# A hybrid decoder step on one core: turned token chunks of the first feed-forward pair on three banks, and gate rows multiplied earlier

## The chip, the cores and the metric

The kernel runs on one core of a Trainium2 chip. The metric is device time in microseconds of one execution. The core has TensorE (PE in the profile, with its weight loads listed apart as PEld), VectorE (DVE), ScalarE (ACT), GpSimd (POOL) and SyncE (SP), which starts most of the transfers. Each engine works through its own instructions in order; they wait for one another by semaphores. Matrix products and transposes go into eight PSUM banks of 128 x 512 floats.

## What is computed

One inference step of a decoder layer over 512 prompt tokens and 64 sample tokens (8 sequences of 8). Cut to what matters here:

```python
def decoder_layer(x, c, mix_fn, ...):
    mod = (c @ ada_w_l + ada_b_l)[:, None, :]
    sh1, sc1, g1, sh2, sc2, g2 = jnp.split(mod, 6, axis=-1)
    h = rms_norm(x, ln1_pre_l) * (1 + sc1) + sh1
    mixed, new_state = mix_fn(h @ w_in_l)
    x = x + g1 * rms_norm(mixed @ w_out_l, ln1_post_l)
    h = rms_norm(x, ln2_pre_l) * (1 + sc2) + sh2
    f = jnp.square(jax.nn.relu(h @ w_ff1_l)) @ w_ff2_l
    x = x + g2 * rms_norm(f, ln2_post_l)
    return x, new_state
```

The model width is 1024, the feed-forward width 4096. Everything is 32-bit; each factor of a product is split into a high and a low part, and three products (high x high, high x low, low x high) make one exact enough product.

## The kernel before, in words

The change lies where the mixer's output projection has ended and the feed-forward part begins. The tokens lie in rows (`x_nrm2`, five tiles of up to 128 tokens by 1024 channels); the first feed-forward product wants them with channels on the partitions. So the 1024 channels are turned in eight chunks of 128 (`KC` = 8).

A chunk `kc` goes this way. PE turns it with four transposes into one PSUM bank (`turned_chunk(1, x_nrm2, kc)`, line 955). ScalarE (`turned_hidden(1)`, line 1629) applies scale and shift while it copies it out to `h_raw`, which frees the bank, and then makes the high part, `tok_hi`. VectorE (`split_hidden(1)`, line 2198) makes the low part, `tok_lo` = `h_raw` - `tok_hi`. The 64 sample tokens are turned and split once, ahead of the chunks (`turned_rows`, `stage_rows`).

The weights of the first feed-forward matrix come in 16 pieces of 256 columns; a piece is what the change's title calls a pair (two groups of 128 hidden channels). Each group has two halves of the tokens (256 prompt and 32 sample tokens, 288 columns), so a piece has four units, each of 8 x 3 products. In `hidden_units(0)` (line 1497) the first three units of the first piece run side by side, chunk by chunk: nine products for chunk `kc`, as soon as its high and low parts are there, and then the transposes of chunk `kc + 2`. Chunks 0 and 1 are turned ahead of this loop. The fourth unit and all later pieces follow without this loop. The chunks' banks are given out in `plan_banks` (line 187): even chunks have bank 4, odd ones bank 3. `claim` makes PE wait until the bank's former user has been read out.

Ahead of the chunks PE also spreads the second gate rows (`g2`) over the partitions: `prompt_gate(1, 0)` and `prompt_gate(1, 1)` into banks 5 and 6, `sample_gates(1, ...)` into bank 7, and then runs filler products (`keep_busy(2, 2)`, line 1536). The spread rows stay in these banks until VectorE multiplies them by the second post-norm's weights (`ln_post`) into `gate_p` and `gate_s`, in `gates(1)` (line 2447), which it calls after the second group of hidden channels (line 2537). These rows are read only at the end of the kernel. The weights for it were fetched by GpSimd (line 876) long before. The banks 5, 6 and 7 get their next user in the second feed-forward product (`w2`, banks 3 to 7).

VectorE's order in `split_hidden(1)` is: low part of the sample tokens; low parts of chunks 0 and 1; the second half of the low part of the first weight piece (`split_first_lo(dve, 1)`, line 626); low parts of chunks 2 to 7. The fetch of the third weight piece waits for this split.

Of the kernel before, what the change touches and what calls it, by code (L numbers as in the profile page):

```python
# [17 lines left out]
ALU = mybir.AluOpType  # L18
# [168 lines left out]
def plan_banks():  # L187

    use, count = {}, [0] * 8

    def take(key, bank):
        count[bank] += 1
        use[key] = (bank, count[bank])

    take("cT", 3)
    take("rowsT", 7)
    take(("ada", 1), 0), take(("ada", 5), 1), take(("ada", 3), 2), take(("ada", 7), 2)
    take(("modT", 0, 0), 3), take(("modT", 0, 1), 3)
    for kc in range(KC):
        take(("hT", 0, kc), 4 + (kc if kc < 4 else kc % 2))  # L200
    take(("hTS", 0), 3)
    for i in range(2):
        take(("qi", 2 * i), 6 * i), take(("qi", 2 * i + 1), 6 * i + 1), take(("qiR", i), 2), take(("qiS", i), 2)
    take("kw", 1), take("kiR", 7), take("kiS", 3), take("kiwi", 4)
    take("wiT", 4), take("wiR", 5)
    take("biasrow", 6)
    for t in range(1, NT):
        for h in range(H):
            take(("ix", t, h), (3 if h // 2 % 2 == 0 else 6) + h % 2)
    for bp in range(4):  # L210
        take(("kxT", bp), 5)
        take(("ixS", bp), 6), take(("ixSn", bp), 7)
        if bp == 0:
            take("scS", 3), take("scSn", 4)
    take("hist", 5)
    for kind, i in (("k", 0), ("k", 1), ("q", 0), ("u", 0), ("u", 1), ("q", 1)):
        take((kind, 2 * i), 0), take((kind, 2 * i + 1), 1), take((kind + "R", i), 2), take((kind + "S", i), 2)
    for g in range(NG):
        take(("uo", g), 3 + g % 2)
    for t in range(NT + 1):  # L220
        take(("kout", t), 5 + t % 3)
    for t in range(NT + 1):
        take(("v", t), 3 + t)
    for g in range(NG):
        take(("pm", g), g % 2), take(("pmS", g), 2)
    for n in range(NT * H + 4):
        if n < NT * H:
            take(("lg", n), 3 + n % 2)
        if n >= 5 and n % 2 == 1:
            take(("pv", (n - 5) // 2), 6 + n // 2 % 2)  # L230
        if 2 <= n <= NT * H + 1:
            take(("pT", n - 2), 5 if n % 2 else 2)
        if n >= 2 and n % 4 == 0 and n <= NT * H:
            take(("ada", FILL[n // 2 - 1]), n // 4 % 2)
        if n in MOD_AT:
            take(("modT", 1, MOD_AT.index(n)), (MOD_AT.index(n) + 1) % 2)
    for b in range(DB):
        for c in range(4):
            take(("KT", b, c), (4 * b + c) % 3)
    for bp in range(4):  # L240
        take(("lgS", bp), 3), take(("lgSn", bp), 4)
        take(("pTS", bp), 5), take(("pTSn", bp), 6)
        take(("pvR", bp), 7), take(("pvS", bp), 6)
    take(("gP", 0, 0), 0), take(("gP", 0, 1), 1), take(("gS", 0), 2)
    for nh in range(2):
        for t in range(NT + 1):
            take(("wo", nh, t), LATE_BANK[t] if nh else 3 + t)
    take(("hTS", 1), 3)
    for kc in range(KC):
        take(("hT", 1, kc), 4 - kc % 2)  # L250
    take(("gP", 1, 0), 5), take(("gP", 1, 1), 6), take(("gS", 1), 7)
    for f in range(QF):
        for i in range(4):
            p = 4 * f + i
            if f == 0:
                for u in range(4):
                    take(("w1", 2 * i + u // 2, u % 2), (4 * i + u) % 3)
                continue
            a, b, c = (4, 5, 6) if p % 2 == 0 else (0, 1, 2)
            for product, bank in zip(PRODUCTS, (a, b, a, c, a, c, a)):  # L260
                take((product, p), bank)
        for nh in range(2):
            for t in range(NT + 1):
                take(("w2", f, nh, t), LATE_BANK[t] if nh and f == QF - 1 else 3 + t)
    return use
# [46 lines left out]
def build_program(nc, a, o, spans):  # L312
    ctx = ExitStack()
    with ctx:
# [170 lines left out]
        def full(eng, key):  # L485

            b, n = USE[key]
            eng.wait_ge(bank_full[b], n)
            return psum[b]

        def free(ins, key):

            ins.then_inc(bank_free[USE[key][0]], 1)
# [393 lines left out]
        def _(pe):  # L887
# [67 lines left out]
            def turned_chunk(k, src, kc):  # L955
                out = claim(("hT", k, kc))
                for t in range(NT):
                    last = turn(out[:, 128 * t:128 * t + 128], src[:, t, 128 * kc:128 * kc + 128], 128)
                done(last, ("hT", k, kc))
# [537 lines left out]
            def hidden_units(p):  # L1497

                if p >= 4:
                    for product in PRODUCTS:  # L1500
                        product_steps(product, p)
                    return

                hi, lo, _ = piece("w1", p) if p else parts_of(AT[("w1", 0)])
                units = [(j, x) for j in range(2) for x in range(2)]
                if p == 0:
                    pe.wait_ge(S["hs_lo"], 2)
                    pe.wait_ge(S["first_lo"], 1)
                    outs = [claim(("w1", j, x)) for j, x in units[:3]]
                    for kc in range(KC):  # L1510
                        pe.wait_ge(S["h_hi"], KC + kc + 1)
                        pe.wait_ge(S["h_low"], KC + kc + 1)
                        if kc == 4:
                            low_done(pe, AT[("w1", 0)])
                        for out, (j, x) in zip(outs, units):
                            last = unit_step(out, hi, lo, j, x, kc)
                            if kc == KC - 1:
                                done(last, ("w1", j, x))
                        if kc + 2 < KC:
                            turned_chunk(1, x_nrm2, kc + 2)  # L1520
                    units = units[3:]
                for j, x in units:
                    key = ("w1", 2 * p + j, x)
                    out = claim(key)
                    for kc in range(KC):
                        last = unit_step(out, hi, lo, j, x, kc)
                    done(last, key)
# [7 lines left out]
            evacuated(pe, ("gS", 0))  # L1535
            keep_busy(2, 2)
            pe.wait_ge(S["normed"], 2 * (NT + 1))
            for kc in range(2):
                turned_chunk(1, x_nrm2, kc)
            for f in range(QF):  # L1540
                for i in range(4):
# [540 lines left out]
        def _(dve):  # L2082
# [94 lines left out]
            def weight_sums(p, which):  # L2177
# [3 lines left out]
                for j in which:  # L2181
# [13 lines left out]
                        ins = nc.vector.tensor_tensor(s4, quarter(p, 1, 0), s2, ALU.subtract)  # L2195
                    ins.then_inc(S["summed"], 1)

            def split_hidden(k, chunks=range(KC)):
                if k:
                    dve.wait_ge(S["hs_hi"], 2)  # L2200
                    minus(tok_lo[:, :, :, HP:HN], stage_s[:, :, :].rearrange("p c (x t) -> p c x t", x=2), tok_hi[:, :, :, HP:HN])\
                        .then_inc(S["hs_lo"], 1)
                for kc in chunks:
                    dve.wait_ge(S["h_hi"], k * KC + kc + 1)
                    if k:
                        minus(tok_lo[:, kc, :, 0:HP], h_raw[:, kc, :, 0:HP], tok_hi[:, kc, :, 0:HP]).then_inc(S["h_low"], 1)
                        if kc == 1:
                            split_first_lo(dve, 1).then_inc(lo_ready, 1)
                    else:
                        minus(act_lo[:, kc, :], stage[:, kc % 2, :], act_hi[:, kc, :]).then_inc(S["h_low"], 1)  # L2210
                if k == 0 and chunks[-1] == KC - 1:
                    stage_rows(0)
                    dve.wait_ge(S["hs_hi"], 1)
                    minus(act_s[:, :, TS:2 * TS], stage_s[:, :, :], act_s[:, :, 0:TS]).then_inc(S["hs_lo"], 1)
# [229 lines left out]
                    lo_until(AT[("wo", 0)] + 1)  # L2444


            def gates(k):
                dve.wait_ge(S["gain_in"], 16 * (k + 1))
                for j in range(2):
                    s = slice(512 * j, 512 * j + 512)  # L2450
                    free(nc.vector.tensor_tensor(gate_p[:, s], full(dve, ("gP", k, j))[:, :], ln_post[:, s], ALU.mult), ("gP", k, j))
                    r = slice(TS * j, TS * j + TS)
                    ins = nc.vector.tensor_tensor(gate_s[:, s], full(dve, ("gS", k))[r, :], ln_post[r, s], ALU.mult)
                free(ins, ("gS", k))
                evacuated(dve, ("gP", k, 1))
                evacuated(dve, ("gS", k))

            gates(0)
            def left_means(k):

                x = (NT + 1) * (k // 2)
# [66 lines left out]
            for p in range(4):  # L2528
                for n in (2 * p, 2 * p + 1):
# [4 lines left out]
                    hidden_lo(n)  # L2534
                    if n == 1:
                        lo_until(AT[("w1", p)] + 3)
                        gates(1)
                    elif n == 2:
                        dve.wait_ge(S["h_low"], 2 * KC)
                        dve.wait_ge(S["hs_lo"], 2)  # L2540
# [138 lines left out]
```

## Time and profile before

| | us |
|---|---|
| runs: median of 3 (lowest to highest) | 817.33 (816.64 to 817.47) |
| the profiled execution's own time | 811.95 |
| its span | 810.3 |
| PE busy | 771.1 (95%) |
| PE weight loads busy | 621.1 (77%) |
| VectorE busy | 494.6 (61%) |
| ScalarE busy | 380.3 (47%) |
| GpSimd busy | 113.6 (14%) |

Times in the trace are microseconds from the start of the span. The profiled execution's own time is 1.65 us over its span; the median of the runs, taken without a profile, is 5.4 us above it. The first feed-forward pair's chunks run from about 404 to 424 us, the output projection ends at about 398 us, and the feed-forward part lasts until about 804 us. Busy time is a share over the whole span; what one stretch is worth is read from its own rows.

### The profile page before, as it was taken

What the parts mean: (1) busy time and instruction counts of PE and PEld (TensorE: products, weight loads), DVE (VectorE), ACT (ScalarE), POOL (GpSimd) and SP (SyncE); (2) the same over time, 40 slices, a digit from 0 to 9 for tenths busy, and PEclk for the clock granted to TensorE, in tenths of its full rate; (3) what the DMA queues carried; (4) which work ended last, traced back from release to release, by engine and by line L of the source; (5) the groups of instructions that cost most, each with busy time, mean ns of one, the idle gap of its engine ahead of it and who ended that gap; (6) DMA issues with size and microseconds to landing.
All of it is one profiled execution on the core that took longest, in us unless ns stands there. A gap on an engine that the chain in (4) does not pass through costs nothing.

```text
span 810.3 us, 12914 instructions
## 1 busy us (share of the span) xinstructions
PE 771.1 (95%) x4704; PEld 621.1 (77%) x4704; DVE 494.6 (61%) x989; ACT 380.3 (47%) x786; POOL 113.6 (14%) x160
## 2 busy tenths in 40 slices
PE   6899999999989989899989999999999999999997
PEld 2566577788745666577679988999889988899885
DVE  0533678999778954444746743387247845387565
ACT  4535532234466744424664432487125752178432
POOL 2034223259424320010000000000000000000000
PEclk9999999999999999999999999999999999999999
DMA  8924431213499269773313322123311341132603
GB/s 312 371 77 134 137 113 45 73 53 124 156 327 387 81 226 353 271 260 101 116 53 105 105 88 68 53 87 123 104 53 53 105 156 58 48 105 94 232 0 117
DMA packets 68289, 111.87 MB, mean 138 GB/s; under 512 B 5426, under 2 KB 30590, under 8 KB 68090
## 3 DMA queue, kind: packets, MB, share of 16 engines
q1 hardware_dynamic: 62114, 96.08, 35.0%
q0 software_dynamic: 4224, 10.37, 4.0%
q10 hardware_dynamic: 1888, 4.59, 1.5%
q8 instruction: 38, 0.62, 0.3%
q14 instruction: 25, 0.20, 0.1%
HBM read 103.62 MB, written 9.09 MB: 139 GB/s over the span
## 4 chain that ended last, share of the span: by engine, by line
PE 81%; DVE 4%; ACT 2%; issue 2%; DMA 1%; POOL 0%; DVEq 0%; ACTq 0%
PE bank L909 77%; PE bank L912 4%; DMA out_v_p<-stage 1%; ACT w_split L1556 1%; DVE keys L2094 1%; DVE probs L2375 1%; DVE probs L2363 0%; DVE act_lo L2094 0%; ACT stage L1581 0%; ACT h_raw L1581 0%; DVE w_split L615 0%; DVE tok_lo L2094 0%; DVE x_res L2470 0%; ACT tok_hi L1581 0%; DVE x_nrm L2113 0%
## 5 line engine op out<-in xcount | busy, mean ns | idle before, releaser
L909 PE MATMUL bank<-w_split,hid_hi 128*128 128x512 f32 x512 | 158.9, 391 | 0.0
L909 PE MATMUL bank<-tok_hi,w_split 128*128 128x288 f32 x640 | 132.6, 297 | 4.3 <-DVE tok_lo L2094 3.6
L909 PEld LDWEIGHTS bank<-w_split,hid_hi 128*128 128x128 f32 x512 | 96.0, 188 | 20.5
L909 PEld LDWEIGHTS bank<-tok_hi,w_split 128*128 128x128 f32 x640 | 104.5, 189 | 5.5 <-ACT tok_hi L1581 2.7
L909 PE MATMUL bank<-w_split,hid_lo 128*128 128x512 f32 x256 | 100.2, 391 | 0.0
L909 PE MATMUL bank<-act_hi,w_split 128*128 128x512 f32 (+1 forms) x272 | 95.1, 407 | 1.9 <-DVE act_lo L2094 1.8
L909 PE MATMUL bank<-tok_lo,w_split 128*128 128x288 f32 x320 | 94.6, 296 | 0.0
L2094 DVE TENSOR_TENSOR w_split<-raw,w_split 128x512 fp32r<-128x512 f32 x84 | 54.7, 683 | 42.3 <-ACT w_split L1581 42.3
L1581 ACT ACTIVATE w_split<-raw 128x512 fp32r<-128x512 f32 x84 | 48.4, 622 | 59.8 <-PE bank L909 55.8
L909 PEld LDWEIGHTS bank<-act_hi,w_split 128*128 128x128 f32 (+1 forms) x272 | 50.3, 185 | 20.5 <-issue 7.1
L615 DVE TENSOR_TENSOR w_split<-raw,w_split 128x2048 fp32r<-128x2048 f32 (+2 forms) x21 | 46.1, 2194 | 32.5 <-ACT w_split L1556 32.3
L909 PEld LDWEIGHTS bank<-tok_lo,w_split 128*128 128x128 f32 x320 | 60.5, 189 | 0.1
L909 PE MATMUL bank<-w_split,act_hi 128*128 128x512 f32 x192 | 59.7, 392 | 0.4 <-DVE act_s L2094 0.4
L909 PE MATMUL bank<-mix_hi,w_split 128*128 128x288 f32 x288 | 59.1, 294 | 0.0
L1556 ACT ACTIVATE w_split<-raw 128x2048 fp32r<-128x2048 f32 (+2 forms) x24 | 43.3, 1804 | 31.1 <-PE bank L909 28.7
L879 POOL DMA_DIRECT2D x_res<-x_saved x1 | 0.5, 531 | 398.9 <-PE bank L909 398.9
L909 PEld LDWEIGHTS bank<-w_split,hid_lo 128*128 128x128 f32 x256 | 48.1, 188 | 10.8
L909 PE MATMUL bank<-act_lo,w_split 128*128 128x512 f32 (+1 forms) x136 | 53.1, 390 | 0.0
L909 PEld LDWEIGHTS bank<-mix_hi,w_split 128*128 128x128 f32 x288 | 46.9, 188 | 0.0
L909 PE MATMUL bank<-mix_lo,w_split 128*128 128x288 f32 x144 | 42.5, 295 | 0.0
L909 PEld LDWEIGHTS bank<-w_split,act_hi 128*128 128x128 f32 x192 | 35.6, 188 | 8.4 <-issue 1.3
L909 PE MATMUL bank<-w_split,act_lo 128*128 128x512 f32 x96 | 37.4, 390 | 0.0
(283 smaller groups left out, 1405.4 us busy)
## 6 DMA issues: line engine op xcount, KB each, us to landing
raw<-in_w_ff SPq DMA_DIRECT2D x32, 1024.0 KB, 5.3
raw<-in_w_in SPq DMA_DIRECT2D x10, 1024.0 KB, 5.4
ada_rooms<-in_ada_w SPq DMA_DIRECT2D x10, 1024.0 KB, 9.4
raw<-in_ada_w SPq DMA_DIRECT2D x8, 1024.0 KB, 10.0
pages<-in_ada_w SPq DMA_DIRECT2D x6, 1024.0 KB, 8.2
pages<-in_cache_k SPq DMA_DIRECT2D x24, 256.0 KB, 5.5
v_pages<-in_cache_v SPq DMA_DIRECT2D x24, 256.0 KB, 5.5
raw<-in_w_out SPq DMA_DIRECT2D x4, 1024.0 KB, 8.8
```

Source lines behind the costliest of these rows:

```text
L615: return ops.tensor_tensor(lo, r, hi.bitcast(F32), ALU.subtract)
L879: pool.dma_start(x_res[:, 0:NT, :], x_saved[:, 0:NT, :]).then_inc(S["x_back"], 16)
L909: return nc.tensor.matmul(out, lhsT, rhs, start=start, stop=stop, skip_group_check=True)
L912: return nc.tensor.transpose(out, in_, cc("ident")[0:k, 0:k])
L1556: return nc.scalar.activation(hi, r, ACT.Copy)
L1581: return nc.scalar.activation(out, in_, func, **kw)
L2094: return nc.vector.tensor_tensor(out, x, hi.bitcast(F32), ALU.subtract)
L2375: nc.vector.tensor_scalar(probs[:, m % 3, 0:L], probs[:, m % 3, 0:L], soft[:, m % 3, 3:4], None, ALU.mult).then_inc(S["probs_ok"], 1)
```

## The change

Four things are changed. Chunk banks: the eight chunks go round banks 4, 3 and 6 in place of 4 and 3; bank 6 has the right half of the spread gate rows before chunk 2. Order on PE: chunks 0, 1 and 2 are turned ahead of the loop, and inside it the transposes of chunk `kc + 3` follow the products of chunk `kc`. Gate rows on VectorE: `gates(1)` is taken apart. The right prompt half is multiplied right after the low part of the sample tokens (which lets go of bank 6), the left prompt half after chunk 0, the two sample halves after chunks 2 and 3. The call after the second group of hidden channels is gone, with its two waits. For the first gate rows the four multiplications stand as before, by the new helpers. The diff:

```diff
@@ plan_banks
     for kc in range(KC):
-        take(("hT", 1, kc), 4 - kc % 2)
-    take(("gP", 1, 0), 5), take(("gP", 1, 1), 6), take(("gS", 1), 7)
+        if kc == 2:
+            take(("gP", 1, 0), 5), take(("gP", 1, 1), 6), take(("gS", 1), 7)
+        take(("hT", 1, kc), (4, 3, 6)[kc % 3])
@@ hidden_units, the loop over the chunks
-                        if kc + 2 < KC:
-                            turned_chunk(1, x_nrm2, kc + 2)
+                        if kc + 3 < KC:
+                            turned_chunk(1, x_nrm2, kc + 3)
@@ PE, ahead of the feed-forward part
-            for kc in range(2):
+            for kc in range(3):
                 turned_chunk(1, x_nrm2, kc)
@@ VectorE
+            def prompt_gain(k, j):
+
+                s = slice(512 * j, 512 * j + 512)
+                dve.wait_ge(S["gain_in"], 16 * (k + 1))
+                free(nc.vector.tensor_tensor(gate_p[:, s], full(dve, ("gP", k, j))[:, :], ln_post[:, s], ALU.mult), ("gP", k, j))
+
+            def sample_gain(k, j):
+
+                s, r = slice(512 * j, 512 * j + 512), slice(TS * j, TS * j + TS)
+                ins = nc.vector.tensor_tensor(gate_s[:, s], full(dve, ("gS", k))[r, :], ln_post[r, s], ALU.mult)
+                if j:
+                    free(ins, ("gS", k))
+
             def split_hidden(k, chunks=range(KC)):
                 if k:
                     dve.wait_ge(S["hs_hi"], 2)
                     minus(tok_lo[:, :, :, HP:HN], stage_s[:, :, :].rearrange("p c (x t) -> p c x t", x=2), tok_hi[:, :, :, HP:HN])\
                         .then_inc(S["hs_lo"], 1)
+                    dve.wait_ge(S["residual"], NT + 1)
+                    prompt_gain(1, 1)
                 for kc in chunks:
                     dve.wait_ge(S["h_hi"], k * KC + kc + 1)
                     if k:
                         minus(tok_lo[:, kc, :, 0:HP], h_raw[:, kc, :, 0:HP], tok_hi[:, kc, :, 0:HP]).then_inc(S["h_low"], 1)
-                        if kc == 1:
+                        if kc == 0:
+                            prompt_gain(1, 0)
+                        elif kc == 1:
                             split_first_lo(dve, 1).then_inc(lo_ready, 1)
+                        elif kc in (2, 3):
+                            sample_gain(1, kc - 2)
@@ VectorE, after the second group of hidden channels
                     if n == 1:
                         lo_until(AT[("w1", p)] + 3)
-                        gates(1)
```

## Rows read from the trace of the kernel before

**Rows 1.** The page: span, and TensorE's busy time, share and instructions.

```profile
span 810.3 us, 12914 instructions
PE 771.1 (95%) x4704; PEld 621.1 (77%) x4704; DVE 494.6 (61%) x989; ACT 380.3 (47%) x786; POOL 113.6 (14%) x160
```

**Rows 2.** Chain that ended last (start, length), and weight loads' waits from 424.

```profile
422.46 381.77 PE bank L909 x2225
...
PEld bank L909 <- DVE w_split L2094: 0.4, 1, 0.4
```

**Rows 3.** PE's timeline: start, length, operation; in brackets idle time before and releaser.

```profile
403.82 1.09 PE L912 MATMUL bank<-cst,x_nrm 128*128 128x128 f32 x8 [0.72 <-DVE x_nrm L2113]
406.82 0.58 PE L909 MATMUL bank<-tok_hi,w_split 128*128 128x288 f32 x1 [1.91 <-DVE tok_lo L2094]
...
409.12 0.94 PE L912 MATMUL bank<-cst,x_nrm 128*128 128x128 f32 x4
409.82 0.38 PE L909 MATMUL bank<-tok_hi,w_split 128*128 128x288 f32 x1
...
412.41 0.37 PE L909 MATMUL bank<-tok_hi,w_split 128*128 128x288 f32 x1 [0.73 <-DVE tok_lo L2094]
...
413.67 0.60 PE L912 MATMUL bank<-cst,x_nrm 128*128 128x128 f32 x4
414.04 0.37 PE L909 MATMUL bank<-tok_hi,w_split 128*128 128x288 f32 x1
...
417.84 0.60 PE L912 MATMUL bank<-cst,x_nrm 128*128 128x128 f32 x4
...
420.79 0.37 PE L909 MATMUL bank<-tok_hi,w_split 128*128 128x288 f32 x1 [0.68 <-DVE tok_lo L2094]
...
422.46 0.37 PE L909 MATMUL bank<-tok_hi,w_split 128*128 128x288 f32 x1 [0.25 <-DVE tok_lo L2094]
```

**Rows 4.** ScalarE's timeline, chunks 0 and 1, and the weight split after chunk 7.

```profile
404.51 0.78 ACT L1581 ACTIVATE h_raw<-bank,mod_t 128x512 f32<-128x512 f32 x1 [0.49 <-PE bank L912]
405.32 0.63 ACT L1581 ACTIVATE tok_hi<-h_raw 128x512 fp32r<-128x512 f32 x1
405.86 0.76 ACT L1581 ACTIVATE h_raw<-bank,mod_t 128x512 f32<-128x512 f32 x1
406.65 0.63 ACT L1581 ACTIVATE tok_hi<-h_raw 128x512 fp32r<-128x512 f32 x1
...
421.50 1.90 ACT L1556 ACTIVATE w_split<-raw 128x2048 fp32r<-128x2048 f32 x1
```

**Rows 5.** VectorE's timeline: sample rows, chunks 0 and 1, weight splits, first gate multiplication.

```profile
403.68 0.68 DVE L2094 TENSOR_TENSOR tok_lo<-stage_s,tok_hi 128x512 fp32r<-128x512 f32 x1
405.98 0.69 DVE L2094 TENSOR_TENSOR tok_lo<-h_raw,tok_hi 128x512 fp32r<-128x512 f32 x1 [1.62 <-ACT tok_hi L1581]
407.31 0.69 DVE L2094 TENSOR_TENSOR tok_lo<-h_raw,tok_hi 128x512 fp32r<-128x512 f32 x1 [0.64 <-ACT tok_hi L1581]
407.92 1.22 DVE L632 TENSOR_TENSOR w_split<-raw,w_split 128x1024 fp32r<-128x1024 f32 x1
...
423.43 2.29 DVE L615 TENSOR_TENSOR w_split<-raw,w_split 128x2048 fp32r<-128x2048 f32 x1 [1.11 <-ACT w_split L1556]
...
433.87 0.68 DVE L2451 TENSOR_TENSOR gate_p<-bank,ln_post 128x512 f32<-128x512 f32 x1
```

**Rows 6.** Stretches: length, busy us (instructions) by engine, granted clock, DMA share, GB/s.

```profile
225.00:230.00 5.00, 3.28 (x20) 1.81 (x18) 4.07 (x13) 3.57 (x9) 0.90 (x2) 1.00 0.93 291
...
313.30:317.10 3.80, 3.80 (x34) 3.52 (x34) 2.40 (x5) 2.60 (x5) 0.00 (x0) 1.00 1.05 396
...
404.90:406.40 1.50, 0.01 (x1) 0.00 (x0) 0.42 (x1) 1.47 (x3) 0.00 (x0) 1.00 0.00 0
406.40:409.80 3.40, 2.98 (x13) 2.99 (x14) 2.10 (x3) 0.85 (x2) 0.00 (x0) 0.50 0.00 0
```

**Rows 7.** PE's timeline near 227 us: start, length, operation, idle time before.

```profile
227.46 1.98 PE L909 MATMUL bank<-cst 128*128 128x512 f32 x4 [1.56 <-DVE act_s L2097]
```

More of the change, by code:

```diff
@@ L2444, in _ @@
                     lo_until(AT[("wo", 0)] + 1)
[L2447 to L2458, printed above, removed]
+            for j in range(2):
+                prompt_gain(0, j)
+                sample_gain(0, j)
+            evacuated(dve, ("gP", 0, 1))
+            evacuated(dve, ("gS", 0))
             def left_means(k):
```

## Prediction

> **What bounds the kernel now.** I read the page first: TensorE (PE) is busy for 771.1 of 810.3 us [rows 1]. The chain of waits, read in order of time, says the same more sharply: from 422.46 us on one piece of PE work runs for 381.77 us, and the waits after 424 us show no wait of PE and one of 0.4 us in its weight loads [rows 2]. So whatever brings PE sooner to 422.46 should move the end by the same amount. The stretch just ahead of that point is the one that the change touches, so I read it on each engine's timeline.
>
> There PE works through the eight token chunks of the first feed-forward pair. Call T(k) the start of chunk k's four transposes and C(k) the start of its nine products. In the PE rows C(0) is 406.82, C(1) 409.82, C(2) 412.41 and C(7) 422.46, with idle time of 1.91, 0.73, 0.68 and 0.25 us in front of some of them [rows 3]. The reason is a loop through three engines. A turned chunk goes to ScalarE (two passes: h_raw, then tok_hi), to VectorE (tok_lo) and back to PE. ScalarE's second pass starts 0.81 us after its first, VectorE starts 0.66 us after that (405.32 to 405.98), and PE 0.84 us later (405.98 to 406.82) [rows 3 to 5]. On PE the whole trip is T(6) 417.84 to C(6) 420.79, 2.95 us [rows 3]. PE's own steps at full clock are 1.26 us from C to the next T (412.41 to 413.67) and 0.37 us from T to the next C if nothing lacks (413.67 to 414.04): 1.63 us for each chunk [rows 3]. Turned two ahead, T(k+2) follows C(k), so two chunks can't take less than 1.26 + 2.95 = 4.21 us where PE needs 3.26. The sequence loses about 0.95 us for each pair.
>
> The clock matters too. TensorE's granted clock was 0.50 (1.2 GHz) from 406.40 to 409.80 and 1.00 (2.4 GHz) before; ahead of the fall PE had done almost nothing for 1.5 us [rows 6]. At that level chunk 0's nine products took 406.82 to 409.12, 2.30 us in place of 1.26 [rows 3].
>
> **The change part by part.** *Three ahead.* Chunk 2 is now turned before the first products, and T(k+3) follows C(k). For chunks 3 to 7 the trip has 1.26 us of the next chunk's products and 0.37 us of transposes more to hide in, so 2.95 us lies within 1.63 + 1.63. ScalarE's load is 0.81 us for the first pass and 0.54 us until the next chunk's first pass can start (the second chunk's second pass begins at 406.65, 1.33 us after 405.32), about 1.35 us for each chunk and under 1.63 [rows 4]. So PE runs at its own pace until the last chunk, whose transposes have nothing behind chunk 4's products but chunks 5 and 6. With the clock full throughout: C(4) = 406.82 + 4 x 1.63 = 413.34, T(7) = C(4) + 1.26 = 414.60, C(7) = T(7) + 2.95 = 417.55. PE alone would reach it at 417.4, so this is the chain's. Against 422.46 that is 4.91 us sooner. With the clock falling as before, T(3) = 409.12 and C(1) = 409.82 stay, C(4) = 409.82 + 3 x 1.63 = 414.71, T(7) = 415.97, C(7) = 418.92: 3.54 us sooner.
>
> *Chunk 2's early transposes.* They need bank 6, which now holds the right half of the second gate rows, so VectorE must first multiply that half out, and PE, which works in order, has the first products queued behind this wait. VectorE starts the sample rows' low part at 403.68, is through at 404.36 and then idles until 405.98 (1.62 us) [rows 5]. The multiplication takes 0.68 us as it does now at 433.87 [rows 5]; I put it at 404.3 to 405.0. PE sees it some 0.15 us later (405.98 + 0.69 to 406.82), at 405.2, and four transposes take half of the eight's 1.09 us [rows 3, 5]. They end at 405.7, and C(0) can't start before 406.82 for the trip of chunk 0 anyway. Cost nothing, with 1.1 us to spare; with that cover gone, up to the 0.55 us of transposes.
>
> *The other three gate multiplications.* The left prompt half goes between tok_lo of chunks 0 and 1, where VectorE idles for 0.64 us; one such instruction lets the next start 0.61 us after it (407.31 to 407.92) [rows 5]. It fits but for some 0.05 us, and PE needs chunk 1 later than that. The two sample halves follow tok_lo of chunks 2 and 3, when VectorE has 0.6 us of 1.63 filled. The tightest place is chunk 2: the second half of the first weights' low part stays after chunk 1 (407.92, 1.22 us) [rows 5], so tok_lo of chunk 2 can't start before 409.1 and C(2) not before 409.9; the full clock asks for C(2) at 410.08. I take zero; the other end is all four on the path, 4 x 0.68 = 2.7 us, far from the rows since three of the four have idle time at their place. Below nothing they can't go: PE wasn't waiting for them.
>
> *What goes away.* The four multiplications and their waits at 433.87 after the first pair took VectorE some 2.6 us [rows 5]. PE waits for nothing there [rows 2], so this gives nothing.
>
> *What follows chunk 7.* ScalarE splits the next weights after its last chunk (421.50), VectorE their low part (423.43, 2.29 us, so 425.7) [rows 4, 5], and PE wants them after 33 more products; at nine in 1.26 us that is 4.6 us after 422.46, about 427.1. All of these are tied to chunk 7, so they move with it and the 1.4 us between stays. The fetch of the third weight piece hangs on the split at 407.92, which stays where it is. No queue is moved past: the change issues no DMA.
>
> **The clock's term.** In the idle stretch PE now turns chunk 2, so its longest idle there becomes 406.82 - 405.7 = 1.1 us in place of 1.91. Elsewhere 1.56 us of idle time (ahead of 227.46) left the clock at 1.00 [rows 6, 7]. 1.1 is on that side of it and 1.91 on the other, so I take the clock as kept: the whole 4.91 us.
> The Trainium skill ("TensorE: Matmul & The Clock Gate", Part 4: PE-mode transpose) says that in one kernel transposes did not bring the full clock, as they do not count as busy like other products. By that rule the added four would not help and the sum would be 3.54 us, a rival below. Here the granted clock was 1.00 all through 34 transposes in a row from 313.3 to 317.1 [rows 6], which speaks against it, though not beyond doubt, as the engine had been busy with products just before.
>
> **Sum.** The profiled execution took 811.95 us for a span of 810.3. Less 4.91 it would be 807.04. The median of the runs, 817.33, is 5.4 us above it; I take the same saving from it: 812.4 us.
>
> **The rivals.**
> 1. The clock does the same in both kernels. If it falls in both (transposes don't hold it, or the fall depends on more than the idle time), the gain is 3.54 us. If it falls in neither, in executions where the old kernel kept it too, then the old one has T(2) = 408.08, C(2) = 411.03 and, with pairs of 4.21 us, C(7) near 421.1, and the gain is again 3.5. Either way 813.8 us. For it: one profile shows the fall, the timed runs don't tell their clock.
> 2. The early hand-over misses: bank 6 comes free late, or the multiplications sit in front of tok_lo at chunks 1 to 3, so that PE waits at C(0) to C(2). One to three times 0.6 us come off the 3.54 to 4.91: gains of 1.7 to 3, 814.3 to 815.6 us. Against it the idle time on VectorE in [rows 5].
> 3. PE's early start is lost later, where VectorE or ScalarE can't follow: no change, about 817 us. For it only the single 0.4 us in [rows 2], and these engines start earlier too.
> 4. Slower: the clock falls near 406 us and doesn't come back at 409.8, since the loop, fuller but with transposes between, keeps the low level. At 1.2 GHz each chunk with its transposes takes 2.30 + 0.70 us (406.82 to 409.82), 1.37 more than 1.63. It turns to a loss after about three and a half further chunks at that level (3.54 + 1.37, divided by 1.37); the whole loop and the following unit at it would cost some 10 us, for a time near 822. Against it: after the fall the clock came back while PE ran the same mixture.
>
> **How the numbers follow.** Forecast (clock kept now, lost before) 0.46; rival 1 0.37; rival 2 0.09; rival 3 0.05; rival 4 0.03. A measurement of this kernel can tell about 0.2%, 1.6 us, from no change. Faster by more: 0.46 + 0.37 + 0.08 (nearly all of rival 2) = 0.91; within: 0.06; slower: 0.03. For the range: at best PE reaches C(7) by itself, 5.1 us, and the runs spread by 0.8 us, so 811.4; above, rivals 1 and most of 2, to 815.4.
>
> **What would show it.** Right: four transposes near 405.2; gate_p multiplications at about 404.3 and 406.6; transposes for chunk 3 right behind chunk 0's products; no idle time of PE between C(0) and C(6) and at most 0.2 us ahead of C(7), which stands near 417.6; granted clock 1.00 from 403 to 424; the uninterrupted PE piece of about 382 us unchanged. The clock term is wrong if a stretch at 0.50 is still there, with C(7) near 418.9. The steps on VectorE are wrong if PE still waits for tok_lo at C(1) to C(4), or for gate_p ahead of chunk 2's transposes. The sum is wrong if the long piece after C(7) has grown.

## The result and the profile after

| | before | after |
|---|---|---|
| median of 8 runs (lowest to highest), us | 816.97 (814.86 to 820.31) | 810.36 (806.59 to 813.90) |
| ratio after to before, 95% interval | | 0.9924 (0.9899 to 0.9948) |
| profiled execution, us | 811.95 | 807.42 |
| its span, us, and mean granted clock | 810.3, 0.997 | 805.7, 0.998 |

The change makes the kernel faster by 6.6 us between the medians (interval of the ratio: 4.2 to 8.3 us). I had said 812.4 us in a range of 811.4 to 815.4, so the time lies 1 us below the range. The two profiled executions are 4.5 us apart.

The page after, beside [rows 1]:

```profile
span 805.7 us, 12915 instructions
PE 769.2 (95%) x4704; PEld 619.7 (77%) x4704; DVE 494.2 (61%) x989; ACT 380.4 (47%) x786; POOL 113.7 (14%) x160
```

PE's timeline after, with the columns of [rows 3]:

```profile
404.22 1.86 PE L913 MATMUL bank<-cst,x_nrm 128*128 128x128 f32 x12 [0.72 <-DVE x_nrm L2114]
407.22 0.37 PE L910 MATMUL bank<-tok_hi,w_split 128*128 128x288 f32 x1 [1.15 <-DVE tok_lo L2095]
...
408.49 0.60 PE L913 MATMUL bank<-cst,x_nrm 128*128 128x128 f32 x4
408.84 0.38 PE L910 MATMUL bank<-tok_hi,w_split 128*128 128x288 f32 x1
...
414.99 0.60 PE L913 MATMUL bank<-cst,x_nrm 128*128 128x128 f32 x4
415.34 0.38 PE L910 MATMUL bank<-tok_hi,w_split 128*128 128x288 f32 x1
...
417.67 0.64 PE L910 MATMUL bank<-tok_hi,w_split 128*128 128x288 f32 x2
```

Three chunks (12 transposes) are turned at once. The first products come at 407.22 after 1.15 us of idle time; from then on no row shows idle time. Chunk 0's products take 1.27 us to the next transposes, not 2.30, and each further chunk 1.62 to 1.63 us (407.22, 408.84, 410.46, ...). Only ahead of chunk 7 is a small hole: the row at 417.67 holds chunk 6's last product and chunk 7's first, and it is 0.64 us long where its like have 0.43. The row behind it starts at 418.15, and a chunk's second product starts 0.21 us after its first elsewhere, so C(7) is at about 417.94.

Stretches of the kernel after, with the columns of [rows 6]: the granted clock is 1.00 throughout, and PE counts as busy without a gap from 408 on.

```profile
406.00:407.00 1.00, 0.07 (x1) 0.00 (x0) 0.62 (x2) 1.00 (x2) 0.00 (x0) 1.00 0.00 0
...
408.00:412.00 4.00, 4.00 (x34) 4.00 (x34) 3.97 (x6) 3.62 (x6) 0.00 (x0) 1.00 0.29 58
412.00:420.00 8.00, 8.00 (x63) 7.74 (x61) 3.92 (x6) 6.82 (x10) 0.00 (x0) 1.00 0.30 105
```

VectorE's timeline after, beside [rows 5]:

```profile
404.68 0.68 DVE L2203 TENSOR_TENSOR gate_p<-bank,ln_post 128x512 f32<-128x512 f32 x1
...
406.99 0.68 DVE L2203 TENSOR_TENSOR gate_p<-bank,ln_post 128x512 f32<-128x512 f32 x1
...
409.46 0.69 DVE L2095 TENSOR_TENSOR tok_lo<-h_raw,tok_hi 128x512 fp32r<-128x512 f32 x1
410.06 0.68 DVE L2208 TENSOR_TENSOR gate_s<-bank,ln_post 64x512 f32<-64x512 f32 x1
...
411.37 0.69 DVE L2208 TENSOR_TENSOR gate_s<-bank,ln_post 64x512 f32<-64x512 f32 x1
```

All four gate multiplications stand in the places they were given, and the low part of chunk 2 (409.46) starts as soon as the weight split ahead of it (408.32, 1.22 us) lets it, with PE's products for it at 410.46.

To compare executions whose earlier work took different time, one measure serves below. The chain of waits names the first transposes of this loop and the long PE piece that ends the feed-forward part; the time from the start of the one to the end of the other is the **passage**. The chain, start and length, of the kernel after:

```profile
404.22 0.67 PE bank L913 x4
...
415.58 384.13 PE bank L910 x2243
```

Passage after: 415.58 + 384.13 - 404.22 = 395.49 us. Before, with the first transposes at 403.82 [rows 3] and the piece of [rows 2]: 422.46 + 381.77 - 403.82 = 400.41 us. The difference is 4.92 us; the working had 4.91. The spans are 0.3 us less apart, as the loop started 0.40 us later in this execution and what follows the long piece was 0.08 us shorter. So the working of the loop held, and the question was why the medians are 6.6 us apart.

### The profile page after: what moved, and what is told of

Read it like the earlier page. It is cut to its first block, busy times and chain, and to the rows that moved or that the text cites. A ratio compares the mean times of both kernels' runs of the same rounds, so it can differ in the third digit from the quotient of the medians.

```text
span 805.7 us, 12915 instructions
## 1 busy us (share of the span) xinstructions
PE 769.2 (95%) x4704; PEld 619.7 (77%) x4704; DVE 494.2 (61%) x989; ACT 380.4 (47%) x786; POOL 113.7 (14%) x160
## 4 chain that ended last, share of the span: by engine, by line
PE 81%; DVE 4%; ACT 2%; issue 1%; DMA 1%; POOL 0%; DVEq 0%; ACTq 0%
PE bank L910 78%; PE bank L913 4%; DMA out_v_p<-stage 1%; ACT w_split L1557 1%; DVE keys L2095 1%; DVE probs L2395 1%; DVE probs L2383 0%; DVE act_lo L2095 0%; ACT stage L1582 0%; DVE w_split L616 0%; DVE x_res L2483 0%; DVE x_nrm L2114 0%; POOL near L848 0%; DVE k_t L2417 0%; ACT near L1582 0%
```

## The experiments

**The kernel before, unchanged.**

> The kernel before, unchanged, to see the granted clock of many executions. Measured so far: 816.97 us before, 810.36 after, 6.6 us apart, where the two profiles are 4.5 us apart (811.95 and 807.42). Theory A, the clock: in most executions of the kernel before the clock falls more often than in the one profiled (mean 0.997), so the runs at 815 to 820 us have a mean clock near 0.985 to 0.993, and time and clock go together, about 1.4 to 1.7 us for each stretch of 3.4 us at 0.50 (0.002 of mean clock). Theory B: the clock stays near 0.997 in the slower executions, and they lose time in transfers or waits that the profile of before doesn't show.

Median 815.74 us (813.04 to 819.65), as the runs of before beside it, 815.93 (811.88 to 819.39). The mean clock of its executions goes from 0.995 (813.0 us) to 0.986 (819.7 us), time and clock together; a line through the 75 executions of the table further below falls by 1.3 us for each 0.002 of mean clock. The profiled one took 813.4 us of span. Its chain, the stretches at the edges of the one with a lower clock ahead of the loop, and the PE row in front of that:

```profile
406.94 0.67 PE bank L912 x4
...
409.94 2.50 PE bank L909 x9
...
425.59 381.78 PE bank L909 x2225
```

```profile
81.00:82.00 1.00, 0.85 (x5) 0.35 (x3) 0.65 (x3) 0.26 (x3) 0.40 (x2) 0.90 0.04 12
82.00:83.00 1.00, 1.00 (x3) 0.68 (x3) 0.00 (x0) 0.37 (x2) 0.92 (x2) 0.50 0.46 85
...
88.00:89.00 1.00, 1.00 (x5) 0.42 (x5) 0.80 (x2) 0.05 (x1) 0.64 (x1) 0.68 0.00 0
```

```profile
79.44 0.42 PE L909 MATMUL bank<-cst,stage 128*64 128x64 f32 x4 [1.65 <-DVE keys L2094]
```

The passage is 400.43 us, that of the first profile to 0.02 us. Chunk 0's nine products take 2.50 us on the chain, so the clock fell in the loop here too. But the loop begins 3.1 us later, and the clock was at 0.50 from 82 to 88 us, which the first profile of before doesn't have, though PE idles there in the same way (1.64 us ahead of 79.22). Theory A holds: executions differ in how often the clock falls, in this profile ahead of the loop, and theory B falls.

**The changed kernel, unchanged.**

> The changed kernel, unchanged, beside the kernel before on one chip. Theory A: the executions scatter from 806.5 (clock 0.998) to 814 (0.990) as they did before, with the gain against the kernel before again 5 to 8 us, of which 3.5 us is the loop and the rest clock. Theory B: the gain is the same 4.5 us between executions of equal clock and of unequal clock.

Median 811.22 us, ratio 0.9931 (0.9907 to 0.9956), 4.7 us between the medians. That is below the 5 to 8 us that theory A had here and near theory B's 4.5; the interval, 3.6 to 7.6 us, holds both. Its profile has the clock at 0.50 near 33 and from 84 to 90 us; the passage is 395.51 us all the same:

```profile
33.00:34.00 1.00, 1.00 (x3) 0.82 (x4) 0.21 (x1) 0.97 (x2) 0.00 (x0) 0.50 1.11 352
...
86.00:87.00 1.00, 1.00 (x9) 0.78 (x7) 0.38 (x2) 0.00 (x0) 0.00 (x0) 0.50 1.08 385
```

```profile
408.72 0.67 PE bank L913 x4
...
420.09 384.14 PE bank L910 x2243
```

**Only the gate multiplications moved.**

> Only the gate multiplications are moved early (right prompt half ahead of chunk 0, left after chunk 0, sample halves after chunks 2 and 3); the chunks stay on banks 4 and 3, turned two ahead. Theory A and the prediction: no gain and no loss, within 1 us of the kernel before, since VectorE idles at these places and PE waits for nothing behind the old place. Rival: the late multiplications held something up, and this part alone brings 1 to 2 us.

```diff
 (the changed kernel, but)
-        if kc == 2:
-            take(("gP", 1, 0), 5), take(("gP", 1, 1), 6), take(("gS", 1), 7)
-        take(("hT", 1, kc), (4, 3, 6)[kc % 3])
+        take(("hT", 1, kc), 4 - kc % 2)
+    take(("gP", 1, 0), 5), take(("gP", 1, 1), 6), take(("gS", 1), 7)
 ...
-                        if kc + 3 < KC:
-                            turned_chunk(1, x_nrm2, kc + 3)
+                        if kc + 2 < KC:
+                            turned_chunk(1, x_nrm2, kc + 2)
 ...
-            for kc in range(3):
+            for kc in range(2):
                 turned_chunk(1, x_nrm2, kc)
```

Median 816.34 us, ratio 1.000 (0.9977 to 1.0024). The chain, and VectorE's first two multiplications:

```profile
408.09 0.67 PE bank L912 x4
...
411.09 2.50 PE bank L909 x9
...
426.70 381.77 PE bank L909 x2225
```

```profile
408.55 0.69 DVE L2202 TENSOR_TENSOR gate_p<-bank,ln_post 128x512 f32<-128x512 f32 x1
...
410.87 0.68 DVE L2202 TENSOR_TENSOR gate_p<-bank,ln_post 128x512 f32<-128x512 f32 x1
```

The passage is 400.38 us, that of before, and chunk 0's products take 2.50 us again. The moves by themselves give nothing and cost nothing.

**Only the clock kept.**

> The kernel before with two more filler calls (four products of 512 columns, about 1.9 us) right behind the transposes of chunks 0 and 1, in the idle stretch from 404.9 to 406.8; nothing else is changed. Theory A: the clock no longer falls at 406.4, and 1.4 us of the difference come back by themselves; if most executions of the kernel before lose more clock in this loop than the profiled one, up to 3.4 us. Rival (the clock here plays no part in the runs): no change, or up to 0.3 us slower where the filler ends after 406.8.

```diff
             for kc in range(2):
                 turned_chunk(1, x_nrm2, kc)
+            keep_busy(2, 2)
```

Median 814.63 us, 1.3 us under the 815.93 of before beside it, ratio 0.9976 (0.9955 to 0.9997). The chain, and the loop's stretch:

```profile
408.14 0.67 PE bank L912 x4
...
411.15 1.42 PE bank L909 x9
...
425.42 381.78 PE bank L909 x2225
```

```profile
404.00:412.00 8.00, 7.09 (x28) 3.45 (x25) 5.60 (x10) 5.69 (x12) 0.00 (x0) 1.00 0.28 116
```

The clock stays at 1.00, chunk 0's products take 1.42 us in place of 2.50, and the passage is 399.06 us: 1.35 us less than before. That is the clock's term alone (1.37 in the working, 4.91 less 3.54). What is left to the kernel after, 399.06 to 395.49, is 3.57 us for turning three ahead (3.54 in the working).

**Four more transposes and nothing else.**

> The kernel before with chunk 1 turned twice into the same bank: four more transposes and nothing else ahead of the first products, so the idle time there goes from 1.9 to about 1.4 us. Theory A (transposes hold the clock as other work does): no stretch at 0.50 near 406 us, the best executions have a mean clock of 0.998 as with the filler products, and the time is 1.4 us under the kernel before. Rival, the skill's rule on transposes: the clock falls at 406 as before, the best executions stay at 0.997, no change of time.

```diff
-            for kc in range(2):
-                turned_chunk(1, x_nrm2, kc)
+            turned_chunk(1, x_nrm2, 0)
+            out = claim(("hT", 1, 1))
+            for _ in range(2):
+                for t in range(NT):
+                    last = turn(out[:, 128 * t:128 * t + 128], x_nrm2[:, t, 128:256], 128)
+            done(last, ("hT", 1, 1))
```

Median 814.43 us, 2.0 us under the 816.40 of before beside it, ratio 0.9979 (0.9962 to 0.9997).

```profile
406.96 0.67 PE bank L912 x4
...
424.25 381.78 PE bank L909 x2225
```

```profile
404.00:412.00 8.00, 5.80 (x34) 4.05 (x33) 5.63 (x9) 5.21 (x10) 0.00 (x0) 1.00 0.16 66
```

No stretch at 0.50 in the loop, passage 399.07 us: four transposes, with 1.48 us of idle time left behind them, did what four filler products did. The Trainium skill ("TensorE: Matmul & The Clock Gate", Part 4: PE-mode transpose) says that in one kernel the full clock didn't engage for transposes, as they don't count as busy in the way of other products. This profile doesn't agree: with four transposes more and nothing else the granted clock stayed at 1.00 in the loop. The expected best executions at a mean clock of 0.998 didn't turn up (0.991 to 0.994 in all), so some clock was lost elsewhere in each; in the profiled one from 82 to 89 us.

**The changed kernel with a long idle stretch.**

> The changed kernel without the two filler calls ahead of the chunks (2 us of products), so that PE idles some 2.6 us before the transposes and the clock should fall near the loop. It prices the three-ahead order with the clock lost. Theory A: a stretch at 0.50 of 3.4 us (or two) beside the loop, best executions at mean clock 0.997 or less, 1.4 to 1.7 us slower than the changed kernel for each stretch, and the rest of the loop still without waits of PE. Rival: the early transposes alone keep the clock and the time stays within 0.5 us.

```diff
             evacuated(pe, ("gS", 0))
-            keep_busy(2, 2)
```

This expectation missed. Median 810.33 us, two of six executions at a mean clock of 0.998. PE's timeline, the chain and the loop's stretch:

```profile
408.09 1.81 PE L913 MATMUL bank<-cst,x_nrm 128*128 128x128 f32 x12 [2.48 <-issue]
411.07 0.37 PE L910 MATMUL bank<-tok_hi,w_split 128*128 128x288 f32 x1 [1.16 <-DVE tok_lo L2094]
```

```profile
408.09 0.64 PE bank L913 x4
...
419.44 384.14 PE bank L910 x2243
```

```profile
404.00:412.00 8.00, 4.26 (x25) 2.54 (x22) 6.78 (x12) 6.07 (x11) 0.00 (x0) 1.00 0.27 112
```

An idle stretch of 2.48 us, longer than the 1.91 us ahead of the fall in the kernel before, left the clock at 1.00; the passage is 395.49 us. The rival, that the clock is kept and the time stays, holds. So the longest idle stretch isn't what decides, and three-ahead turning with the clock lost could not be priced.

**Only the multiplication that frees bank 6 moved.**

> The changed kernel with only the right prompt half multiplied early (it holds bank 6); the left half and both sample halves go back behind the second group of hidden channels. The prediction's step (the other three fill idle time, their move gives nothing): within 1 us of the changed kernel, no wait of PE for them. Rival: their move is part of the gain, and this kernel is 1 to 2 us slower than the changed one.

```diff
 (the changed kernel, but)
-                        if kc == 0:
-                            prompt_gain(1, 0)
-                        elif kc == 1:
+                        if kc == 1:
                             split_first_lo(dve, 1).then_inc(lo_ready, 1)
-                        elif kc in (2, 3):
-                            sample_gain(1, kc - 2)
 ...
                     if n == 1:
                         lo_until(AT[("w1", p)] + 3)
+                        sample_gain(1, 0)
+                        prompt_gain(1, 0)
+                        sample_gain(1, 1)
```

Median 809.16 us, ratio to before 0.9902 (0.9875 to 0.9929).

```profile
405.79 0.67 PE bank L913 x4
...
417.17 384.12 PE bank L910 x2243
```

```profile
406.26 0.68 DVE L2203 TENSOR_TENSOR gate_p<-bank,ln_post 128x512 f32<-128x512 f32 x1
430.58 0.68 DVE L2208 TENSOR_TENSOR gate_s<-bank,ln_post 64x512 f32<-64x512 f32 x1
```

Passage 395.50 us: the three other moves are no part of the gain. Its six executions were quicker than the changed kernel's in this series (812.11), but at a mean clock of 0.996 against 0.991. In its profile the clock fell near 33 and 231 us, ahead of the edited place and not at it, so I take this as no merit of the edit; that is argued and not shown.

**The changed kernel once more.**

> The changed kernel a third time, beside the kernel before. The first two comparisons gave 6.6 and 4.7 us between medians, each with an interval of some 4 us. If the step at fault is that I took three runs for the scatter of all, the third lies anywhere from 4 to 7 us, and the three together near the 4.9 us of the working. Rival: the true gain is 6 us or more, and the third is again above 5.5.

Median 812.11 us against 817.36, ratio 0.9933 (0.9913 to 0.9953), 5.3 us.

```profile
409.73 0.67 PE bank L913 x4
...
421.10 384.15 PE bank L910 x2243
```

Passage 395.52 us; the loop began 5.5 us later than in the first profile of the same kernel. All executions with a known clock, over the series:

| kernel | executions | median (lowest to highest), us | mean us | mean clock |
|---|---|---|---|---|
| before | 75 | 816.51 (811.42 to 819.90) | 816.19 | 0.9909 |
| changed | 26 | 810.82 (806.59 to 813.90) | 810.84 | 0.9926 |

The means are 5.35 us apart. With a standard deviation of 2.0 us in each, that is good to some 0.9 us if executions are independent, which includes the 4.9 us of the working and excludes neither 4.5 nor 6.2. They may not be independent: in this series the changed kernel's ten executions have mean clocks of 0.987 to 0.994, the six with one gate early 0.994 to 0.998. And a line fitted to the time and mean clock of all 101 puts the kernels 4.2 us apart at equal clock (an estimate), where the passage with the clock kept in both gives 3.57; what makes up the rest isn't shown.

**Filler at the early idle places of the changed kernel.**

> The changed kernel with filler products (512, 512 and 256 columns in 3 passes of the array, about 1.4 us) in the idle stretch from 77.7 to 79.3 us, long before the change's place; there the profiles of the first four runs show the clock at 0.50 for two stretches from 82 to 89 us. Theory A (the scatter of the executions of both kernels is clock lost there and near 33 us): no more stretches at 82 to 89, the slow executions vanish in part, the median falls from about 811 to 808 or 809. Rival (the scatter comes from elsewhere): median stays near 811.

```diff
+            keep_busy(5, 1)
+            mm(psum[5][:, 0:256], cc("ident"), cst[:, 0:256], True, True)
             evacuated(pe, "kw")
             evacuated(pe, "kiR")
```

Median 808.81 us, ratio to before 0.9911 (0.9884 to 0.9939). From 81 to 90 us the clock is now 1.00, but it was lost near 34 us:

```profile
33.00:35.00 2.00, 2.00 (x8) 0.84 (x10) 0.94 (x2) 1.69 (x3) 0.00 (x0) 0.50 1.09 359
81.00:90.00 9.00, 8.84 (x59) 5.70 (x59) 5.29 (x12) 4.07 (x15) 2.35 (x5) 1.00 0.42 135
```

> As the run before, with a further filler call (two products of 512 columns, 0.9 us) in the idle stretch from 30.7 to 32 us. Theory A: nearly all executions at mean clock 0.997 or 0.998, median 807 to 808, scatter under 2 us. Rival: as the run before, or slower by what the filler takes, up to 0.9 us.

```diff
                 outs0 = [claim(("qi", j)) for j in range(2)]
+                keep_busy(USE["qi", 0][0], 1)
```

Median 809.06 us, ratio 0.9911 (0.9885 to 0.9937). The filler stood behind the wait for the first split weights and so filled only part of the idle stretch. Against the expectation the median is not below that with the first filler alone, and the executions spread over 3.5 us. The profile has no loss before 90 us, but a long one from 193 and a shorter one near 238 us:

```profile
193.00:198.00 5.00, 5.00 (x19) 4.31 (x20) 4.89 (x8) 2.06 (x4) 4.92 (x3) 0.50 0.53 192
```

> The changed kernel with 1.4 us of filler products in the idle stretch from 77.7 us, again, now beside the changed kernel itself. If the clock lost at 82 to 89 us is what slows most executions: median 1.5 to 2.5 us under the changed kernel's of this series. Rival: its first result (808.8, six runs) was scatter, and the two medians lie within 1 us.

Median 809.36 us, ratio 0.9909 (0.9882 to 0.9937), beside the changed kernel's 0.9933 (0.9913 to 0.9953). The medians are 2.75 us apart, more than the 1.5 to 2.5 us expected.

> As the run before, and one filler call (two products of 512 columns, 0.9 us) at 30.7 us, now ahead of the wait for the first split weights, where the earlier attempt came behind it. If clock lost near 33 us is the next largest part: another 0.5 to 1 us less, no stretch at 0.50 before 90 us in the profile. Rival: stretches move to later idle places (192 and 238 us, as in the earlier attempt) and the median stays.

```diff
+                keep_busy(0, 1)
                 hi0, lo0, both0 = piece("qi", 0)
```

Median 809.37 us, ratio 0.9901 (0.9874 to 0.9928): no lower than the run before, so the rival holds. In its profile the clock was lost near 193, 230 and 343 us:

```profile
193.00:195.00 2.00, 2.00 (x11) 1.92 (x11) 1.93 (x5) 0.69 (x2) 1.92 (x3) 0.50 0.55 206
229.00:232.00 3.00, 2.46 (x4) 0.82 (x4) 2.84 (x12) 2.02 (x6) 0.83 (x2) 0.74 0.99 356
341.00:345.00 4.00, 2.87 (x46) 1.52 (x48) 2.29 (x1) 1.62 (x3) 0.00 (x0) 0.76 0.03 9
```

The loss from 82 to 89 us is gone in all four profiles with the filler at 78 us and present in seven of the ten without it. The twelve executions with that filler alone have a mean of 809.1 us against the changed kernel's 810.8, so this version is the quickest of those with a fair number of executions. But the kernel with one gate early was as quick without any filler, the intervals overlap, and losses turned up at other places. Whether the filler brings these 1.7 us is not settled.

## Why the prediction was right or wrong

- *What bounds the kernel; the loop's trip of 2.95 us; 1.63 us for each chunk on PE.* Right. The rows after show 1.63 us from chunk to chunk, chunk 7 limited by its trip (414.99 to 417.94), and the work from C(7) to the end of the long piece at 799.71 unchanged at 381.77 us.
- *Three ahead, 3.54 us.* Right: 3.57 us, from the passage with the clock kept in both.
- *Chunk 2's early transposes cost nothing.* Right: the multiplication that frees bank 6 ran at 404.68, right behind the sample rows' low part where VectorE idled before, and the first products kept the distance of 3.00 us from the first transposes (403.82 to 406.82 before, 404.22 to 407.22 after).
- *The other gate multiplications and the removed ones give nothing.* Right: with only these moves the passage was 400.38 against 400.41 us, and with only the needed one 395.50 against 395.49.
- *The clock's term, 1.37 us.* Its size was right (1.35 us), and it went as I had said: the three profiles with two chunks ahead and nothing in the gap have the fall in the loop, no other has it, and none of the 75 executions of the kernel before has a mean clock above 0.997, where four of the changed kernel's 26 reach 0.998. The reason I gave for it fell. I went by the longest idle stretch, 1.1 us against 1.91; with 2.48 us in one stretch the clock stayed, and after 1.65 us ahead of 79 us it fell in one execution of the kernel before and stayed in another after 1.64. The outcome was right by luck as far as that reason goes; what decides is open.
- *The rule on transposes, rival 1's first half.* By it the gain would have been 3.54 us. The run with four more transposes speaks against it here.
- *The sum on the median, "I take the same saving from it: 812.4 us", and the range with "the runs spread by 0.8 us".* **This is the step that failed.** The saving was within 0.01 us of the passage (in part by luck, as its two terms were off by 0.03 and 0.02 us in opposite directions), but the time to which I applied it, and the scatter I gave it, were those of three runs. 75 executions of the kernel before go from 811.4 to 819.9 us, with a median of 816.5, 0.8 us under the 817.33 that I subtracted from. From 816.5 the same sum gives 811.6 us. The measured median lies 1.2 us lower still. Its eight runs lost little clock: their mean clock is 0.9945, three of them at 0.998, where the 18 later runs of the same kernel have 0.9918. For the eight runs of before beside them the clock isn't on record, so how much of the 1.2 us this explains stays open; over all 26 runs the median is 810.82. The profiled execution's time, 5.4 us under the median, had been in the table: it said that executions scatter far more than 0.8 us, and I carried the gap along without asking for it.
- *Rivals.* Equal clock in both (813.8), a missed hand-over, a gain lost later and a persisting low clock: none took place in a profile. (The gains of 1.7 to 3 us in rival 2 start from 3.54 alone; with the clock kept, 4.91, they would have been 3.1 to 4.3.)

## What to carry to other kernels

Where transposes feed products through two other engines, write down the trip (here 2.95 us) and PE's own step (1.63 us): turned two ahead the trip didn't fit, three ahead it did, and the sum came out to 0.03 us. Compare passages between two marks that enclose the change; ends of executions carry everything that happened before. And if the profiled time lies outside the spread of the runs, the spread is not known: the range needs that gap in it.

## What the runs showed of the hardware

The granted clock of TensorE fell to its lower level at different places in executions of one and the same kernel. Of the changed kernel's three profiles one shows no fall ahead of the loop, one falls near 33 and from 84 to 90 us, and one from 82 to 92 and from 197 to 201 us; other versions show falls near 193, 230, 238 and 343 us. Each lasted 3.4 us or more. With no fall ahead of it the loop began at 403.8 to 404.2 us, with the most at 409.7 us. At the loop of the kernel before, however, the clock fell in each of the three profiles that kept its order. A single stretch at 0.50 there cost 1.35 us. And an idle stretch of 2.48 us did not bring a fall where one of 1.91 us, with 0.72 us ahead of it and eight transposes between, did.
